# The first block's residual held with features on partitions

## What was changed

The residual of the first block is kept as `XT`, eight tiles of 128 features by 512 tokens, and `x` and `mem` arrive transposed from the host as `xT` and `memT`. A new `out_columns` replaces `out_project` at five of the six output projections: the weights are the stationary operand, the result comes out with features on partitions, and for each of the eight tiles the addition, the norm weight with the split, and the square are done as the tile is finished. The norm's factor per token is left out of the operands and is applied when the projections' banks are read: a matmul by ones sums the squares (`Scales`, and `Memory` for the memory rows), ScalarE takes the root, VectorE the reciprocal. Where the factor runs along the columns VectorE alone reads the banks. In the FFN the gate's copy moves from ScalarE to VectorE and becomes a product, and the product with `up` gets a second one. The last `out_project` of the block adds the old residual by transposing `XT` into its banks, 32 times, and copies the banks to `X`. The bias rows are computed in the first memory attention instead of at the start. The operand slots are laid out anew.

```diff
+        self.XT = nc.alloc_sbuf_tensor_at("XT", [P, KD, SEQ], F32, offset=base)
+        self.MT = nc.alloc_sbuf_tensor_at("MT", [P, KD, SIDE], F32, offset=base + TX * D * 4)
...
-                if act_fn:
+                if rows:
+                    by, scales = rows
+                    scales.wait(eng)
+                    eng.tensor_tensor(dst(m, a, b), src, by(a, b), ALU.mult).then_inc(*freed.up(1))
+                elif act_fn:
...
+            if turned is not None and q == 0:
+                for m in range(KQ):
+                    pe.matmul(bank(c, t)[:, m * P:(m + 1) * P], turned[:, KQ * c + m, t * P:(t + 1) * P], k.ident,
+                              start=m == 0, stop=False)
...
+class Scales:
+    def __init__(self, k, name, after, banks):
+        self.k, self.after, self.banks, self.seen = k, after, banks, []
+        self.s_sums, self.s_root, self.s_scale = stage_sems(k, name, "pe:norm_sums", "act:norm_root", "dve:norm_scale")
+    def wait(self, eng):
+        if eng not in self.seen:
+            self.seen.append(eng)
+            eng.wait_ge(*self.s_scale(len(self.banks)))
+    def tensor(self, pe, g):
+        if g != self.after:
+            return
+        k = self.k
+        for b in self.banks:
+            k.wait_bank(pe, b)
+        pe.wait_ge(*k.summed)
+        ins = pe.matmul(k.ps[:, self.banks[0], :], k.ones[:], k.sum_of_squares, start=True, stop=True)
+        for t in range(TX if len(self.banks) > 1 else 0):
+            ins = pe.matmul(k.ps[:, self.banks[1], 2 * t:2 * t + 2], k.sum_of_squares[:, t * P:(t + 1) * P],
+                            k.ones[:, 0:2], start=True, stop=True)
+        ins.then_inc(*self.s_sums.up(1))
+        for i, b in enumerate(self.banks):
+            k.bank_free[b] = self.s_root(i + 1)
+    def scalar(self, act, i):
+        if i != 2:
+            return
+        k = self.k
+        act.wait_ge(*self.s_sums(1))
+        act.activation(k.scale[:], k.ps[:, self.banks[0], :], ACT.Sqrt, scale=1.0 / D,
+                       bias=k.eps[:, 0:1]).then_inc(*self.s_root.up(1))
+        if len(self.banks) > 1:
+            act.activation(k.token_scale[:, 0:TX], ap(k.ps[:, self.banks[1], :], 0, [[2, TX]]), ACT.Sqrt, scale=1.0 / D,
+                           bias=k.eps[:, 0:1]).then_inc(*self.s_root.up(1))
+    def vector(self, dve, i):
+        if i != 2:
+            return
+        k = self.k
+        dve.wait_ge(*self.s_root(1))
+        dve.reciprocal(k.scale[:], k.scale[:]).then_inc(*self.s_scale.up(1))
+        if len(self.banks) > 1:
+            dve.wait_ge(*self.s_root(2))
+            dve.reciprocal(k.token_scale[:, 0:TX], k.token_scale[:, 0:TX]).then_inc(*self.s_scale.up(1))
...
+class Columns:
+    def __init__(self, k, name, home, gain):
+        self.k, self.home, self.gain = k, home, gain
+        self.s_hi, self.s_lo, self.s_sq, self.s_sum = stage_sems(
+            k, name, "act:h_hi", "dve:h_lo", "act:h_sq", "dve:h_sum")
+    def square_at(self, m):
+        k = self.k
+        return (k.squares, k.scale[:])[m % 2] if m else k.sum_of_squares
+    def high(self, act, m):
+        k = self.k
+        act.mul(k.slots[:, self.home[m], 0, :], k.XT[:, m], self.gain(m)).then_inc(*self.s_hi.up(1))
+    def square(self, act, m):
+        if m >= 3:
+            act.wait_ge(*self.s_sum(m - 2))
+        act.activation(self.square_at(m), self.k.XT[:, m], ACT.Square).then_inc(*self.s_sq.up(1))
+    def low(self, dve, m):
+        k = self.k
+        dve.wait_ge(*self.s_hi(m + 1))
+        hi, lo = (k.slots[:, self.home[m], i, :] for i in range(2))
+        dve.scalar_tensor_tensor(lo, k.XT[:, m], self.gain(m), hi.bitcast(F32), ALU.mult,
+                                 ALU.subtract).then_inc(*self.s_lo.up(1))
+    def add(self, dve, m):
+        k = self.k
+        dve.wait_ge(*self.s_sq(m + 1))
+        if m >= 2:
+            dve.wait_ge(*self.s_sum(m - 1))
+        dve.tensor_tensor(k.sum_of_squares, k.sum_of_squares, self.square_at(m), ALU.add).then_inc(*self.s_sum.up(1))
...
+def out_columns(k, name, first, quarters, home, gain, loads=(), flow=True):
+    nk = len(quarters)
+    n = 2 * nk
+    fresh = [q for q, x in enumerate(quarters) if not isinstance(x, list)]
+    s_used, s_added, s_y_hi, s_y_lo = stage_sems(k, name, "pe:used", "dve:dve_freed", "act:y_hi", "dve:y_lo")
+    columns = Columns(k, name, home, gain)
+    s_loaded = stage_sems(k, name, "dma:loaded")[0] if loads else None
+    block = k.block
+    for i in range(n):
+        k.chunk_used[first + i] = s_used(i + 1 if i < n - 2 else n + 2 + 4 * (i - n + 2))
+    done = lambda m: s_used(n - 1 + m)
+    def tiles(q):
+        if q in fresh:
+            return [(k.slot(x), s_y_lo(fresh.index(q) + 1)) for x in quarters[q][1]]
+        return quarters[q]
...
+    @block.tensor
+    def _(pe):
+        if not flow:
+            k.bank_free = {}
+            k.join(pe, "pe", "dve", "act", "pool")
+        for q in range(nk):
+            seen = []
+            for c in range(2):
+                k.wait_split(pe, first + 2 * q + c)
+                w = k.split_chunk(first + 2 * q + c)
+                for m in range(KQ * c, KQ * c + KQ):
+                    if q == 0:
+                        k.wait_bank(pe, m)
+                    for j, (pair, mark) in enumerate(tiles(q)):
+                        if mark[1] not in seen:
+                            seen.append(mark[1])
+                            pe.wait_ge(*mark)
+                        ins = split_products(pe, k.ps[:, m, :], [v[:, j, (m % KQ) * P:(m % KQ + 1) * P] for v in w], pair,
+                                             q == 0 and j == 0, q == nk - 1 and j == len(tiles(q)) - 1)
+                    if q == nk - 1:
+                        ins.then_inc(*s_used.up(1))
+                if q < nk - 1:
+                    ins.then_inc(*s_used.up(1))
+    @block.scalar
+    def _(act):
+        k.join(act, "pe", "dve", "act", "pool")
+        for q in range(nk):
+            if q in fresh:
+                src, at = quarters[q]
+                if q >= 2:
+                    act.wait_ge(*s_used(2 * (q - 1)))
+                act.copy(k.slots[:, at[0]:at[0] + len(at), 0, :], src).then_inc(*s_y_hi.up(1))
+            k.hi_until(act, first + 2 * q + 2)
+        for m in range(KD):
+            if m == KQ:
+                k.hi_until(act, first + n + 1)
+            act.wait_ge(*s_added(m + 1))
+            columns.high(act, m)
+            columns.square(act, m)
+    @block.vector
+    def _(dve):
+        k.join(dve, "pe", "dve", "act", "pool")
+        for q in range(nk):
+            if q in fresh:
+                src, at = quarters[q]
+                hi, lo = (k.slots[:, at[0]:at[0] + len(at), i, :] for i in range(2))
+                dve.wait_ge(*s_y_hi(fresh.index(q) + 1))
+                dve.tensor_tensor(lo, src, hi.bitcast(F32), ALU.subtract).then_inc(*s_y_lo.up(1))
+            k.lo_until(dve, first + 2 * q + 2)
+        for m in range(KD):
+            if m == KQ:
+                k.lo_until(dve, first + n + 1)
+            dve.wait_ge(*done(m))
+            dve.tensor_tensor(k.XT[:, m], k.XT[:, m], k.ps[:, m, :], ALU.add).then_inc(*s_added.up(1))
+            if m >= 2:
+                columns.add(dve, m - 1)
+            columns.low(dve, m)
+        columns.add(dve, KD - 1)
+    k.bank_free = {m: s_added(m + 1) for m in range(KD)}
+    columns.done()
...
     @block.sync
     def _(sp):
-        sp.dma_start(k.X[:, 0:TX, :], I["x"][0].rearrange("(t p) d -> p t d", p=P)).then_inc(*s_loaded.up(16))
-        sp.dma_start(k.cols[:], I["cols"]).then_inc(*s_loaded.up(16))
+        sp.dma_start(k.cols[:], I["cols"]).then_inc(*s_cols.up(16))
+        for i in range(4):
+            sp.dma_start(k.XT[:, 2 * i:2 * i + 2], x[:, 2 * i:2 * i + 2]).then_inc(*s_x[i].up(16))
+            if i == 0:
+                k.stream(sp, -1)
...
 def even_mixer(k, W):
-    bias_rows(k, k.arena[0:HEADS8, ARENA - 640:])
-    spare = k.only_x()
-    norm_transpose(k, "ev_norm", list(range(TX)), lambda p, kk: k.col("mix_g0", kk), None, W["hg_qf"])
-    A, S = Arena(k), Arena(k, spare)
+    scales = Scales(k, "ev_scale", 1, (6, 7))
+    rows = (lambda a, b: k.scale[:, a:b], scales)
+    A, S = Arena(k), Arena(k, k.region(8, 4))
...
-            if m < KF:
-                act.wait_ge(*s_gate(m + 1))
-                if m >= 2:
-                    act.wait_ge(*s_conv(m - 1))
-                act.copy(pad[:, m % 2, 2:SEQ + 2], k.ps[:, gate_bank(m), :]).then_inc(*s_copied.up(1))
+            scales.scalar(act, m + 2)
...
+                dve.wait_ge(*s_gate(m + 1))
+                if m >= 2:
+                    dve.wait_ge(*s_conv(m - 1))
+                dve.tensor_tensor(x[:, 2:SEQ + 2], k.ps[:, gate_bank(m), :], k.scale[:], ALU.mult).then_inc(*s_copied.up(1))
...
-                dve.tensor_tensor(act_t[:, v, :], z[:, v % 2], k.ps[:, up_bank(v), :], ALU.mult).then_inc(*s_product.up(1))
```

(146 more changed lines are left out.)

163 lines of the change are left out of this document (108 added, 55 removed).

## The computation

```python
def _rms(x, g):
    y = x * lax.rsqrt(jnp.mean(x * x, axis=-1, keepdims=True) + EPS)
    return y * g

def first_block(x, mem, ...):          # x is 512 tokens x 1024, mem is 256 x 1024
    for l in range(2):
        h = _rms(x, mix_norm_g[l])
        x = x + (_even_mixer(h, ...) if l % 2 == 0 else _odd_mixer(h, ...))
        x = x + _memory_cross_attention(_rms(x, xa_norm_g[l]), _rms(mem, xa_mem_norm_g[l]), ...)
        x = x + _conv_ffn(_rms(x, ffn_norm_g[l]), ...)
    return x
```

## The kernel as it stood

| | before |
|---|---|
| median of 3 executions | 3529.36 us (3528.71 to 3531.3) |
| span of the profiled execution | 3528.9 us |
| TensorE matmul (PE) busy | 3285.4 us, 93% |
| weight loads (PEld) busy | 2683.2 us, 76% |
| VectorE (DVE) busy | 1397.9 us, 40% |
| ScalarE (ACT) busy | 1219.1 us, 35% |
| mean granted TensorE clock | 0.971 of full speed |
| mean DMA rate | 93 GB/s |

### One profiled run, no edit

One profiled execution on the slowest core, in us unless ns is written; L12 is line 12 of the kernel. 1 busy time (PEld: TensorE's weight loads), 2 busy tenths in 40 slices (PEclk: granted clock), 3 DMA queues, 4 the chain that ended last, 5 costly groups with the idle time before them and its releaser, 6 DMA issues. The chain is left out here.

```text
span 3528.9 us, 41233 instructions
## 1 busy us (share of the span) xinstructions
PE 3285.4 (93%) x17560; PEld 2683.2 (76%) x17560; DVE 1397.9 (40%) x1969; ACT 1219.1 (35%) x1849; POOL 1.2 (0%) x6
## 2 busy tenths in 40 slices
PE   6986999999999899999998987899999989889998
PEld 5764787888877688788887865788887877578876
DVE  2753344443342634434423355521125334442233
ACT  3414454222235445422225235521113243342222
POOL 0000000000000000000000000000000000000000
PEclk9998999999999999999999999999999989999999
DMA  3211223765232022387522400322224222033322
GB/s 119 72 67 48 84 96 94 205 179 144 84 111 71 25 84 96 86 208 186 150 87 66 102 13 1 120 62 70 60 60 155 95 63 97 1 107 96 96 96 78
DMA packets 416822, 329.55 MB, mean 93 GB/s; under 512 B 23416, under 2 KB 357816, under 8 KB 416384
## 3 DMA queue, kind: packets, MB, share of 16 engines
q1 hardware_dynamic: 400640, 317.74, 30.3%
q10 hardware_dynamic: 16000, 9.18, 1.1%
HBM read 324.74 MB, written 2.15 MB: 93 GB/s over the span
## 5 line engine op out<-in xcount | busy, mean ns | idle before, releaser
L285 DVE TENSOR_TENSOR w_lo<-raw,w_hi 128x1024 fp32r<-128x1024 f32 (+1 forms) x494 | 570.3, 1196 | 947.9 <-ACT w_hi L273 947.6
L273 ACT CAST w_hi<-raw 128x1024 fp32r<-128x1024 f32 (+1 forms) x494 | 483.6, 1029 | 791.8 <-PE ps L328 611.9
L326 PE MATMUL ps<-hT_hi,w_hi 128*128 128x512 f32 (+2 forms) x1616 | 574.3, 355 | 10.7 <-DVE hT_lo L693 7.5
L327 PE MATMUL ps<-hT_lo,w_hi 128*128 128x512 f32 (+2 forms) x1616 | 566.7, 351 | 0.0
L328 PE MATMUL ps<-hT_hi,w_lo 128*128 128x512 f32 (+2 forms) x1616 | 566.1, 350 | 0.0
L326 PE MATMUL ps<-xT_hi,w_hi 128*128 128x512 f32 x1024 | 418.5, 409 | 45.2 <-DVE arena L742 27.3
L328 PE MATMUL ps<-xT_hi,w_lo 128*128 128x512 f32 x1024 | 402.3, 393 | 0.0
L327 PE MATMUL ps<-xT_lo,w_hi 128*128 128x512 f32 x1024 | 402.0, 393 | 0.0
L326 PE MATMUL ps<-w_hi,hT_hi 128*128 128x512 f32 x904 | 363.4, 402 | 28.4 <-DVE hT_lo L1194 13.9
L327 PE MATMUL ps<-w_lo,hT_hi 128*128 128x512 f32 x904 | 356.2, 394 | 0.0
L328 PE MATMUL ps<-w_hi,hT_lo 128*128 128x512 f32 x904 | 356.0, 394 | 0.0
(11 more groups left out here) (336 smaller groups left out, 3588.6 us busy)
## 6 DMA issues: line engine op xcount, KB each, us to landing
scratch_sb<-in_ada_w SPq DMA_DIRECT2D x96, 512.0 KB, 6.6
raw<-in_ffn_w_in SPq DMA_DIRECT2D x88, 512.0 KB, 7.3
raw<-in_ffn_w_down SPq DMA_DIRECT2D x30, 1024.0 KB, 5.0
raw<-in_ffn_w_gate SPq DMA_DIRECT2D x44, 512.0 KB, 4.0
raw<-in_ffn_w_up SPq DMA_DIRECT2D x44, 512.0 KB, 5.3
raw<-in_ffn_w_out SPq DMA_DIRECT2D x20, 1024.0 KB, 5.1
raw<-in_ev_w_in SPq DMA_DIRECT2D x16, 1024.0 KB, 5.3
raw<-in_xa_w_kv SPq DMA_DIRECT2D x16, 1024.0 KB, 5.2
```

What stands on the lines that cost most here:

```text
L273: act.copy(self.split_chunk(c)[0][:, half], self.raw_chunk(c)[:, half]).then_inc(self.split_hi, 1)
L285: ins = dve.tensor_tensor(lo[:, half], self.raw_chunk(c)[:, half], hi[:, half].bitcast(F32), ALU.subtract)
L326: pe.matmul(out, w[0], x[0], start=first, stop=False)
L327: pe.matmul(out, w[0], x[1], start=False, stop=False)
```

## Forecast, written ahead of the run

The prediction took TensorE, busy 93% of the span, to bound the kernel. Its terms, -26 -47 -3 +8 +5 +6, summed to about -57 us, giving 3472 us, with a range of 3450 to 3496 us.

## On the chip

Run time went down by 1.6%.

The kernel after takes 3476.11 us in the median of 4 executions (3473.78 to 3478.06), beside 3530.31 us for the kernel before in 4 (3528.71 to 3531.3). The ratio is 0.9844, with a 95% interval of 0.9833 to 0.9855: 54.2 us less.

What follows compares the result with a forecast made beforehand.

Steps and rivals of the forecast that it cites:

- The start: Before TensorE's first product: it would come near 15 us instead of 41.44 us, about 26 us earlier.
- The seams: Five places where a stage follows an output projection: TensorE's wait for norm and transposes goes, about 47 us less.
- The slow clock: Products at 0.63 us instead of 0.39 us before the odd mixer, after the clock fell: 3 us less.
- The sums by ones: New TensorE records, one sum per stage over six stages, about 1.1 us a pair: some 8 us more.
- Turning the residual back: Last projection: 32 transposes at 0.12 to 0.2 us each, 4 to 7 us, entered as 5 us more.
- VectorE's added work: Projection evacuations and gate's copy move to VectorE, which already holds TensorE's banks for much of 27.3 us: 6 us more.

## Review

### Why the prediction was right

The main cause: TensorE bounds the kernel, and it no longer stands idle or transposes while the residual is normalised. Its first product comes at 13.70 us instead of 41.44 us, and at the five places where a stage follows an output projection its gap shrank from 43.7 to 3.0 us. That is 27.7 + 40.7 = 68.4 us gained. Of it, 10.6 us for the sums by ones, 7.2 us for turning the residual back, and 4.1 us of new waits in TensorE (2.5 us for loads in the second FFN, 1.6 us for tiles behind the odd mixer's seam) were given again. With about 3 us less of slow clock, an estimate, that leaves some 50 us, beside 54.2 us measured by the medians and 52.8 us by the profiled spans; some 3 us are not assigned. The run that shows the mechanism at the seams kept all of the change but let VectorE begin with the tiles only when the last bank was finished: 3546.31 us, 70.2 us above the kernel after and 16 us above before, with the transposes at the seams still gone. What the seams gain hangs on features being finished tile by tile, under the products of the next tiles.

Point by point, against a predicted 3472 us and a measured 3476.11 us:

- The start was put at 26 us and gave 27.7 us. Moving the bias rows alone, in the kernel before, brought the first product from 41.44 to 33.84 us and the kernel to 3523.3 us; putting the start of the kernel after in series cost 11.9 us (3488.03 us). So the gain is partly work taken away and partly order: loads, the weight chunk's split and the tiles side by side.
- The seams were put at 47 us, five times a mean of the 8.5 and 10.3 us that two of them showed. They gave 40.7 us. This term was mis-sized: the first FFN's seam had only 5.9 us to give, and ahead of the odd mixer 3.0 us stayed, 2.9 us of it a new wait for a weight chunk whose split now stands behind the work on four tiles. And 2.5 us of what the second FFN's seam gave came back 17 us later, where TensorE now waits for weights that are loaded no earlier than before, counted from the seam.
- The slow clock was put at 3 us of gain. The mean granted clock rose from 0.971 to 0.975. In the first 2100 us, 86 products of 512 columns stood in stretches of five or more that were recorded at 0.55 us or longer; now 70 do. In such a stretch one follows the other every 0.43 us instead of 0.23 us, so the 16 are about 3 us, an estimate. It did not come where the prediction read it: behind the odd mixer's seam nine products were slow before and eight are now, and at the start twelve are slow where seven were. Ten slow ones went behind the second FFN's seam, and fourteen at 489 us, inside the first memory attention, while other places differ by a few either way; why the fourteen went is not shown.
- The sums by ones were put at 8 us and take 10.6 us: a pair of records costs 0.86 us, but the factors per token add 0.91 us in four stages, and the memory's own sums 1.8 us.
- Turning the residual back was put at 5 us and takes 7.2 us in the trace; doubling it gave 3483.58 us, 7.5 us more. A product by the identity in fp32 takes two records where a transpose takes one: four of them take 0.90 us, while 32 transposes ran in 3.77 us, 0.12 us each. The Trainium skill, in "TensorE: Matmul & The Clock Gate", Part 4, gives a 128x128 bf16 transpose about 275 ns inside a kernel. The trace has the same length for a record of the fp32 transposes here (a median of 273 ns), and shows besides that such records overlap, so that their number and not their length is what TensorE pays.
- VectorE's added work was put at 6 us of loss. This step failed: the bank reads and the gate's copy cost nothing. With that work alone added to the kernel before (81 us of VectorE's time), it took 3527.61 us (ratio 0.9991, 0.9981 to 1.0000), and TensorE's wait for VectorE's reads of the projections' banks stayed at 32.6 us. In the kernel after, the part of it that the prediction meant is 27.3 us, the same as before. The wait is for VectorE's place in its order beside the recurrence, not for its load: the longest piece, 16.2 us, is the same in all three kernels, and in its first 5.4 us VectorE itself stands idle, waiting for ScalarE. The work on the tiles at the seams, which the term did not name, is where VectorE does make TensorE wait: the 2.9 and 1.6 us at the odd mixer.

The errors partly cancel: the seams gave 6 us less, the additions took 5 us more and a wait for loads of 2.5 us was not foreseen, while VectorE's 6 us were not paid and the start gave 2 us more. That the forecast came within 4 us is in part luck. Without the 6 us for VectorE it would have been 3466 us, 10 us off, and the range of 3450 to 3496 us would have held the measured time all the same.

### What to carry to other kernels

Where one engine bounds the kernel, price a change of layout by that engine's gap from the last product of one stage to the first of the next, one seam at a time; two seams are no mean of five. The gain comes from finishing the output in the order in which the next stage reads its input: with the same layout and the tiles taken late it was all lost. A closed gap also brings TensorE sooner to what is loaded behind it; the loads' place has to be looked at again (2.5 us here). Added work on an engine that is 40% busy was free here, because the wait for it is a wait for its place in the order; a wait that doesn't move when work is added says which of the two it is.

### What the runs showed of the hardware

The reciprocal over a full tile is far dearer than other passes of VectorE. For the row factors at its start the kernel before takes it of 128x4 in 0.18 us; the kernel after takes it of 128x512, six times, as the line's own view shows:

```profile
L1341 DVE RECIPROCAL scale<-scale x6: 3343/3353/3354, 29.7 to 1426.3; 128x512 f32<-128x512 f32 x6
```

That is 3.35 us where an addition of the same shape takes 0.68 us. The Trainium skill, in "VectorE: DVE Perf Modes", "First, the fixed hardware budget", says that the reciprocal is an iterative divide with a repeat count of 8; the trace agrees in so far as it takes 4.9 times an addition. No wait of TensorE for it shows in the line's view.

When TensorE was fed a tile every 2.14 us (the run with the tiles taken late), the granted clock fell: TensorE had worked without a gap up to 360 us, stood idle for 2.4 us and then worked in pieces, and from 365 to 385 us the clock was 0.50, the lower of its two levels of 1.2 and 2.4 GHz. A product was recorded as 0.63 to 0.8 us instead of 0.39 us. So of the 70.2 us that the late tiles cost, the view of waits shows only 33.8 us; the rest is in longer busy time. The rows of the granted clock can miss such a stretch: in the kernel after they show 1.00 from 13.70 to 20 us, while the first twelve products there are recorded at 0.57 to 0.79 us.

Loads can become the limit when a wait ahead of them goes. In the second FFN, four loads of 512 KB took 7.0 us in the median to land, 8.1 us at most, with the DMA engines 94% busy from 1424 to 1435 us. TensorE came to the products 10.7 us after the first issue and waited 2.5 us, where it had 20.3 us in the kernel before and waited for nothing. The view of waits names no releaser for this gap ("issue"); the view of the loaded tile does. An earlier issue of these loads was not run.
